# Differential attention in a two-block network on one Trainium2 core: combine the two maps between the next block's two maxima, scale one map to the other, compact the norm behind it

## The chip, the cores and the metric

The kernel is one program on 1 core of a Trainium2 chip. All arithmetic is float32. The metric is device time in microseconds (us) of one execution. TensorE does the matrix products, VectorE and ScalarE the work on their results, SyncE issues the loads from memory.

## The reference

Two network blocks run one after the other on 512 tokens of width 1024. The change lies in the second block's token mixer, in its differential attention, and in the norm behind it. Cut to that:

```
def diff_attention(q, k_all, v_all, lam):          # 4 heads, 2 maps each, head size 64
    s = jnp.einsum('bhmqd,bhmkd->bhmqk', q, k_all).astype(jnp.float32) * ATTN_SCALE
    pr = jax.nn.softmax(s, axis=-1)
    a = pr[:, :, 0] - lam * pr[:, :, 1]
    return jnp.einsum('bhqk,bhke->bhqe', a.astype(v_all.dtype), v_all)

def diff_post(o, p, lam_init):
    o = rmsnorm_2(o, p['subln_w'], SUBLN_EPS) * (1.0 - lam_init)
    return o.transpose(0, 2, 1, 3).reshape(B, T, H * e)
```

Each of 4 heads has two score maps of 512 queries by 768 keys (256 context tokens and the 512 own ones), a softmax each, their difference weighted by lam, a product with the values (768 by 128), and an RMS norm over the head's 128 outputs.

## The kernel before

**Around the change.** The program is a list of phases. Each engine runs its own part of every phase in order. At the end of a phase each engine waits until all others have ended it; in a phase marked `soft` TensorE alone does not wait. The phases that matter are, in order: `diff_projection` (makes Q, K, V), `diff_attention`, `diff_post` (the norm; next to it four 1 MB weight tiles for the next piece of the block's modulation vector are multiplied, `Adaptive.fills`: `products` and `turn` on TensorE, a copy on ScalarE, small sums on VectorE), `rwkv_projection` and `rwkv_loop`.

**Weights** come through a ring of four slots. SyncE issues the load of tile n when TensorE has finished with tile n-4. The four modulation tiles fill the ring during `diff_projection`. The first four tiles of `rwkv_projection` can thus be issued only when `products` is done. Behind them SyncE waits for the end of `diff_post` on all engines, then issues the masks and small matrices of the recurrence.

**diff_attention** works on 16 units, a head h and a block i of 128 queries. For unit u:

- TensorE makes the scores: for each map one product of 512 and one of 256 columns, with 64 rows of the array each (map 0 in rows 0 to 63, map 1 in rows 64 to 127). Map m has one area of PSUM, so the scores of u+1 in map m wait for the exponential of u in map m.
- VectorE takes the maximum of each map and negates it.
- ScalarE takes the exponential of each map with its row sum.
- VectorE inverts both sums, multiplies one by lam, scales map 1 (`tensor_scalar`), and combines (`scalar_tensor_tensor`), which gives the weighed block.
- TensorE turns the block with six transposes, ScalarE copies it out, and once per head TensorE multiplies by the values (12 instructions of 512 columns), and VectorE copies the result to MIX.

TensorE's order is scores(u), turns(u-1), and values(h-1) behind the turns of unit 4h+1. VectorE's order is combine(u-1), maximum(u, 0), maximum(u, 1). ScalarE's is exponential(u, 0), exponential(u, 1), copy(u-1).

**diff_post** squares all four heads' outputs at once (128x2048), sums them with a 128x128 matrix of equal entries (four products of 512 columns, so that each sum stands in all 128 rows), adds epsilon, takes the reciprocal and the root of 128x2048, and scales MIX. The first product of `rwkv_projection` ("lat") waits for the reciprocal, since it writes the PSUM banks of the sums.

Of the kernel before, what the change touches and what calls it, by code (L numbers as in the profile page):

```python
# [16 lines left out]
ALU = mybir.AluOpType  # L17
ACT = mybir.ActivationFunctionType
AX_X = mybir.AxisListType.X
# [121 lines left out]
def col(k, name, j=0):  # L141
    c = O_VEC + VCOL[name] + j
    return k.M[:, c:c + 1]
# [1681 lines left out]
D_LAM = D_P + 4 * T_ALL  # L1825
assert D_LAM + 256 <= WORDS

# [234 lines left out]
def diff_attention(k):  # L2062

    M = k.M
    Q, K, V = view(M, D_Q, 4, S), view(M, D_K, 4, T_ALL), view(M, D_V, TT, 512)
    MIX = view(M, A_MIX, KD, S)
    PT, PR = view(M, D_PT, 2, TT, S), view(M, D_P, 2, 2, T_ALL)
    small = view(M, O_SML, 2, 2, 2)
    units = [(h, i) for h in range(4) for i in range(4)]
    scored, maxed, raised, ready, turned, copied, valued, taken = (  # L2070
# [3 lines left out]
    TURN = 4  # L2074

    def values(pe, h):
        pe.wait_ge(copied, u0 + 4 * h + 4)
        if h >= 2:
            pe.wait_ge(taken, h0 + h - 1)
        for j in range(TT):  # L2080
            mm = pe.matmul(k.bank[6 + h % 2], V[:, j, h * P:(h + 1) * P], PT[:, h % 2, j, :], start=j == 0, stop=j == TT - 1)  # L2081
        mm.then_inc(valued, 1)

    def tensor(k, pe):
        for u in range(len(units) + 1):
            if u < len(units):
                h, i = units[u]
                for m in range(2):
                    if u >= 1:
                        pe.wait_ge(raised, m0 + 2 * u - 1 + m)  # L2090
                    r = slice(64 * m, 64 * m + 64)
                    pe.matmul(k.bank[2 * m], Q[r, h, i * P:(i + 1) * P], K[r, h, 0:512], start=True, stop=True)
                    pe.matmul(k.bank[2 * m + 1][:, :256], Q[r, h, i * P:(i + 1) * P], K[r, h, 512:768], start=True,
                              stop=True).then_inc(scored, 1)
            if u >= 1:
                v = u - 1
                h, i = units[v]
                pe.wait_ge(ready, v + 1)
                if v >= 1:
                    pe.wait_ge(copied, u0 + v)  # L2100
                for j in range(TT):
                    mm = pe.transpose(k.bank[TURN + j // 4][:, (j % 4) * P:(j % 4 + 1) * P],
                                      PR[:, v % 2, 0, j * P:(j + 1) * P], k.ident)
                mm.then_inc(turned, 1)
                if i == 1 and h >= 1:
                    values(pe, h - 1)
        values(pe, 3)

    def vector(k, dve):
        for u in range(len(units) + 1):  # L2110
            if u >= 1:
                v = u - 1
                h, i = units[v]
                sm, pr = small[:, v % 2], PR[:, v % 2]
                dve.wait_ge(raised, m0 + 2 * v + 2)
# [5 lines left out]
            if u < len(units):  # L2121
                for m in range(2):
                    dve.wait_ge(scored, m0 + 2 * u + m + 1)
                    k.dve.link(dve.tensor_reduce(small[:, u % 2, m, 0:1], score(m), AX_X, ALU.max))
                    dve.tensor_scalar(small[:, u % 2, m, 0:1], small[:, u % 2, m, 0:1], -1.0, None, ALU.mult).then_inc(maxed, 1)
            if u >= 1 and i == 3 and h >= 1:
                take(dve, h - 1)
        take(dve, 3)

    def take(dve, h):  # L2130
        dve.wait_ge(valued, h0 + h + 1)
        dve.tensor_copy(MIX[:, 4 + h, :], k.bank[6 + h % 2]).then_inc(taken, 1)

    def scalar(k, act):
        for u in range(len(units) + 2):
            if u < len(units):
                if u >= 2:
                    act.wait_ge(turned, t0 + u - 1)
                for m in range(2):
                    act.wait_ge(maxed, m0 + 2 * u + m + 1)  # L2140
                    act.activation(PR[:, u % 2, m, :], score(m), ACT.Exp, bias=small[:, u % 2, m, 0:1],
                                   accum_out=small[:, u % 2, m, 1:2]).then_inc(raised, 1)
            if u >= 1 and u - 1 < len(units):
# [3 lines left out]
                if h >= 2:  # L2147
# [3 lines left out]
                               ACT.Copy).then_inc(copied, 1)  # L2151

    return Phase("diff_attention", tensor=tensor, vector=vector, scalar=scalar)


def diff_post(k):

    M = k.M
    O = view(M, A_MIX, KD, S)[:, 4:8, :]
    SQ = view(M, D_PT, 4, S)  # L2160
    squared, summed, inv, rooted = (k.sem(f"diffpost_{x}") for x in ("squared", "summed", "inverted", "rooted"))
    k.diffpost_inverted = inv
    g = M[:, O_SML + 110:O_SML + 111]

    def scalar(k, act):
        act.activation(SQ, O, ACT.Square).then_inc(squared, 1)
        act.wait_ge(inv, 1)
        act.activation(SQ, SQ, ACT.Sqrt).then_inc(rooted, 1)

    def tensor(k, pe):  # L2170
        pe.wait_ge(squared, 1)
        for n in range(4):
            mm = pe.matmul(k.bank[n], k.means, SQ[:, n, :], start=True, stop=True)
        mm.then_inc(summed, 1)

    def vector(k, dve):
        dve.tensor_scalar(g, col(k, "subln_w_2"), 1.0 - LAM_INIT, None, ALU.mult)
        dve.wait_ge(summed, 1)
        k.dve.link(dve.tensor_scalar(SQ, k.psum[:, 0:4 * S].rearrange("p (a b) -> p a b", a=4), D / P, SUBLN_EPS,
                                     ALU.mult, ALU.add))  # L2180
        dve.reciprocal(SQ, SQ).then_inc(inv, 1)
        dve.wait_ge(rooted, 1)
        dve.scalar_tensor_tensor(out=O, in0=O, scalar=g, in1=SQ, op0=ALU.mult, op1=ALU.mult)

    return Phase("diff_post", tensor=tensor, vector=vector, scalar=scalar)
# [35 lines left out]
def rwkv_projection(k):  # L2221
# [47 lines left out]
    def sync(k, sp):  # L2269
# [3 lines left out]
        for s in k.phase_end.values():  # L2273
            sp.wait_ge(s, k.phase_index["diff_post"] + 1)
# [9 lines left out]
    def tensor(k, pe):  # L2284
        for n, (x, f) in enumerate(items):
# [4 lines left out]
            if n == 0:  # L2290
                pe.wait_ge(k.diffpost_inverted, 1)
            two = [k.bank[2 * pair(n)], k.bank[2 * pair(n) + 1]]
            if x == "lat":
# [5 lines left out]
                settle(k, pe, "diff_post")  # L2299
            else:  # L2300
# [3 lines left out]
                block_feature(pe, two[0][0:m, :], wt, c0, m, lambda q: A[:, q, :], KD).then_inc(k.half_done, 1)  # L2304
            if x == "k":
# [756 lines left out]
def second_block_phases(k, stop):  # L3062
# [7 lines left out]
    ph.append(beside(diff_post(k), mods, 1))  # L3070
    ph[-1].soft = True
# [118 lines left out]
```

## Time and profile before

| | |
|---|---|
| time, median of 3 runs | 2756.87 us (2756.48 to 2760.12) |
| time of the profiled execution | 2761.42 us |
| its span | 2759.6 us |
| TensorE matmul busy, of the span | 2532.8 us, 92% |
| VectorE busy | 1274.1 us, 46% |
| ScalarE busy | 518.4 us, 19% |
| granted TensorE clock, mean | 0.959 |
| chain that ended last, by engine | TensorE 86%, VectorE 8%, waits for issue 3%, ScalarE 2% |

The chain that ended last is followed back from the last instruction, at each step to what released it. A granted clock of 1.00 is 2.4 GHz and 0.50 is 1.2 GHz. A product of float32 shows as two TensorE instructions.

### The profile page before, as it was taken

What the parts mean: (1) busy time and instruction counts of PE and PEld (TensorE: products, weight loads), DVE (VectorE), ACT (ScalarE), POOL (GpSimd) and SP (SyncE); (2) the same over time, 40 slices, a digit from 0 to 9 for tenths busy, and PEclk for the clock granted to TensorE, in tenths of its full rate; (3) what the DMA queues carried; (4) which work ended last, traced back from release to release, by engine and by line L of the source; (5) the groups of instructions that cost most, each with busy time, mean ns of one, the idle gap of its engine ahead of it and who ended that gap; (6) DMA issues with size and microseconds to landing.
All of it is one profiled execution on the core that took longest, in us unless ns stands there. A gap on an engine that the chain in (4) does not pass through costs nothing.

```text
span 2759.6 us, 47682 instructions
## 1 busy us (share of the span) xinstructions
PE 2532.8 (92%) x20920; PEld 1907.0 (69%) x20920; DVE 1274.1 (46%) x2317; ACT 518.4 (19%) x1039; POOL 160.1 (6%) x118
## 2 busy tenths in 40 slices
PE   8989999999999999999999986997777789999997
PEld 4745888887555458888875643456677655888886
DVE  3235555523104345555332364445455534777623
ACT  2122110001014321100010141223333222222100
POOL 0000000000000000000000000004332300000000
PEclk9989999999999999999999978999999999999999
DMA  4323222233120032222342103100000023222132
GB/s 160 114 76 122 92 92 89 58 95 111 47 91 17 1 122 92 81 74 71 84 145 75 46 1 84 38 0 3 4 4 4 4 64 121 92 92 79 56 84 73
DMA packets 221175, 190.44 MB, mean 69 GB/s; under 512 B 8727, under 2 KB 219064, under 8 KB 220968
## 3 DMA queue, kind: packets, MB, share of 16 engines
q1 hardware_dynamic: 220674, 187.29, 22.0%
q8 instruction: 166, 2.72, 0.4%
q14 instruction: 41, 0.34, 0.0%
q10 hardware_dynamic: 294, 0.09, 0.0%
HBM read 185.25 MB, written 2.10 MB: 68 GB/s over the span
## 4 chain that ended last, share of the span: by engine, by line
PE 86%; DVE 8%; issue 3%; ACT 2%; POOL 1%; DMA 0%; SPq 0%; DVEq 0%; POOLq 0%; ACTq 0%
PE psum L1466 29%; PE psum L1676 14%; PE psum L512 12%; PE psum L542 5%; PE psum L2427 4%; PE psum L1097 4%; PE psum L2434 3%; PE psum L2972 2%; PE psum L1033 1%; PE psum L2081 1%; PE psum L2511 1%; DVE sbuf L2820 1%; PE psum L1076 1%; PE psum L325 1%; POOL sbuf L427 1%
## 5 line engine op out<-in xcount | busy, mean ns | idle before, releaser
L1466 PE MATMUL psum<-sbuf 128*128 128x256 f32 x3696 | 806.3, 382 | 3.6 <-DVE sbuf L476 1.9
L1466 PEld LDWEIGHTS psum<-sbuf 128*128 128x128 f32 x3696 | 707.6, 192 | 102.0 <-issue 4.3
L1676 PE MATMUL psum<-sbuf 128*128 128x256 f32 x1848 | 404.0, 381 | 11.1 <-DVE sbuf L1694 5.5
L1676 PEld LDWEIGHTS psum<-sbuf 128*128 128x128 f32 x1848 | 352.9, 191 | 61.8 <-DVE sbuf L1694 6.3
L512 PE MATMUL psum<-sbuf 128*128 128x512 f32 (+3 forms) x912 | 344.4, 537 | 4.0 <-DVEq L616 4.0
L512 PEld LDWEIGHTS psum<-sbuf 128*128 128x128 f32 (+2 forms) x912 | 172.0, 190 | 169.7 <-issue 157.6
L1550 DVE TENSOR_TENSOR sbuf<-sbuf,psum 128x256 f32<-128x256 f32 x462 | 178.0, 417 | 201.9 <-PE psum L1466 200.6
L2434 PE MATMUL psum<-sbuf 64*64 64x64 f32 x4992 | 204.7, 231 | 33.3 <-issue 20.9
L2427 PE MATMUL psum<-sbuf 64*64 64x64 f32 (+1 forms) x4544 | 178.3, 231 | 50.6 <-DVE sbuf L2798 31.7
L2434 PEld LDWEIGHTS psum<-sbuf 64*64 64x64 f32 x4992 | 179.3, 141 | 46.4 <-issue 40.4
L2427 PEld LDWEIGHTS psum<-sbuf 64*64 64x64 f32 x4544 | 162.6, 140 | 56.1 <-DVE sbuf L2798 32.8
L427 POOL TENSOR_TENSOR sbuf<-sbuf 128x512 f32<-128x512 f32 x30 | 37.8, 1279 | 1946.0 <-DVE sbuf L413 1945.8
L1712 DVE TENSOR_TENSOR sbuf<-sbuf,psum 128x256 f32<-128x256 f32 x84 | 34.2, 419 | 229.3 <-PE psum L1676 228.9
L542 PE MATMUL psum<-sbuf 128*128 128x256 f32 x640 | 139.7, 379 | 0.0
L542 PEld LDWEIGHTS psum<-sbuf 128*128 128x128 f32 x640 | 121.4, 190 | 19.2 <-issue 2.8
L2820 DVE TENSOR_TENSOR sbuf<-sbuf,psum 128x512 f32<-128x512 f32 (+1 forms) x120 | 73.0, 630 | 127.1 <-PE psum L2427 126.6
L1097 PE MATMUL psum<-sbuf 128*128 128x512 f32 x256 | 116.6, 605 | 0.0
L1486 ACT ACTIVATE sbuf<-sbuf 128x512 f32<-128x512 f32 x44 | 27.7, 630 | 399.7 <-DVE sbuf L1550 399.7
L1145 DVE TENSOR_REDUCE sbuf<-psum 128x1 f32<-128x256 f32 (+3 forms) x80 | 36.8, 460 | 121.8 <-PE psum L1045 70.5
L1097 PEld LDWEIGHTS psum<-sbuf 128*128 128x128 f32 x256 | 48.1, 195 | 53.1 <-issue 53.1
L1536 DVE TENSOR_TENSOR sbuf<-sbuf 128x512 f32<-128x512 f32 x66 | 44.5, 690 | 81.2 <-PE psum L1466 67.1
L2879 POOL TENSOR_TENSOR sbuf<-sbuf 128x512 f32<-128x512 f32 x60 | 74.3, 1274 | 68.2 <-DVE sbuf L2812 68.2
(268 smaller groups left out, 2421.6 us busy)
## 6 DMA issues: line engine op xcount, KB each, us to landing
sbuf<-in_w_mod_dram SPq DMA_DIRECT2D x24, 1024.0 KB, 5.1
sbuf<-in_w_ffn_gate_dram SPq DMA_DIRECT2D x22, 1024.0 KB, 5.5
sbuf<-in_w_ffn_up_dram SPq DMA_DIRECT2D x22, 1024.0 KB, 7.6
sbuf<-in_w_ffn_down_dram SPq DMA_DIRECT2D x32, 704.0 KB, 6.7
sbuf<-in_w_up_dram SPq DMA_DIRECT2D x22, 1024.0 KB, 7.4
sbuf<-in_w_out_dram SPq DMA_DIRECT2D x12, 1024.0 KB, 6.6
sbuf<-in_w_in_dram SPq DMA_DIRECT2D x12, 1024.0 KB, 6.2
sbuf<-in_w_down_dram SPq DMA_DIRECT2D x16, 704.0 KB, 6.1
```

Of the source, the lines that this page charges most:

```text
L427: pool.tensor_tensor(k.H[:, c, :], k.H[:, c, :], j.tmp[:, n % 3, :], ALU.add).then_inc(j.moved, 1)
L512: mm = pe.matmul(bank, w[:, q, c0:c0 + m], rhs(k0 + q), start=start and q == 0, stop=stop and q == kc - 1)
L542: mm = pe.matmul(bank, act_chunk(q), w[:, q, :], start=q == 0, stop=q == kc - 1)
L1097: mm = pe.matmul(bank_of(b), tiles[b // 2][:, q, (b % 2) * P:(b % 2) * P + P], MIX[:, q, :], start=q == 0, stop=q == KD - 1)
L1466: mm = pe.matmul(bank, w[:, q, :], rhs[:, q, :], start=q == 0, stop=q == 3)
L1550: dve.tensor_tensor(out, base, bank_of(u, p, t), ALU.add).then_inc(s["added"], 1)
L1676: mm = pe.matmul(bank_of(g, p), wt[:, q, :], rhs_of[p][:, q, :], start=q == 0, stop=q == UNITS - 1)
L2427: mm = pe.matmul(out[h], lhsT[h], rhs[h], start=start, stop=stop)
L2434: mm = pe.matmul(out[o], lhsT[h], rhs[h], start=start, stop=stop)
L2820: dve.tensor_tensor(xy, xy, new, ALU.subtract).then_inc(sems["xy"], 1)
L2879: pool.tensor_tensor(split(LOFF[lv]), split(GB[g % 2][:, :, 0, :]), both_level(lv), ALU.mult).then_inc(sems["loff"], 1)
L2972: mm = pe.matmul(block_bank(b), tiles[b // 2][:, q, (b % 2) * P:(b % 2 + 1) * P], MIX[:, q, :], start=q == order(b)[0], stop=q == order(b) ...
```

## The change

The edit touches `diff_attention`, `diff_post` and the start of `rwkv_projection`.

- VectorE's order for unit u becomes maximum(u, 0), combine(u-1), maximum(u, 1).
- The combination is no longer normalised by map 0's sum: ratio = lam * total0 / total1, and block = ratio * map1 - map0 (one small instruction with two multiplies and one large one). The output is thus scaled by -total0; the norm behind it takes that out again, with epsilon scaled by total0 squared (`floor`) and the gain's sign turned.
- The exponentials have three buffers in place of two: exponential(u) waits for turns(u-3) in place of turns(u-2).
- values(h-1) stands behind the turns of unit 4h in place of 4h+1, and uses one PSUM bank in place of two. VectorE's copy of its result moves from unit 4h+3 to 4h+2; behind it, in the same unit, ScalarE squares it, and TensorE sums the squares behind the turns of that unit (`diff_sum`, 16 short instructions of 128 columns). The last head's square and sum come at the phase's end and in `diff_post`.
- Sums, root and reciprocal of the norm are kept compact: 128 columns per head, 128x512 in all in place of 128x2048. `diff_spread` spreads them to 128 rows with products (4 heads, 8 instructions of 128 columns each), behind the "lat" products of `rwkv_projection`.
- `diff_attention` becomes soft. "lat" no longer waits for the reciprocal. TensorE's wait for the end of `diff_post` moves behind the next product ("gl"). SyncE's wait ahead of the masks is for the end of `diff_projection` in place of `diff_post`.

```
 def diff_attention(k):
+    PT, PR = view(M, D_PT, 2, TT, S), view(M, D_P, 3, 2, T_ALL)
...
+    def turns(pe, u):
+        pe.wait_ge(ready, u + 1)
+        if u >= 1:
+            pe.wait_ge(copied, u0 + u)
...
     def tensor(k, pe):
-        for u in range(len(units) + 1):
...
-                if i == 1 and h >= 1:
-                    values(pe, h - 1)
+        for u in range(N + 1):
+            if u < N:
+                scores(pe, u)
+            if u >= 1:
+                turns(pe, u - 1)
+                h, i = units[u - 1]
+                if i == 0 and h >= 1:
+                    values(pe, h - 1)
+                if i == 2 and h >= 1:
+                    diff_sum(k, pe, h - 1)
+        values(pe, 3)
...
     def vector(k, dve):
+        for u in range(N + 1):
+            if u < N:
+                maximum(u, 0)
             if u >= 1:
...
-                k.dve.link(dve.reciprocal(sm[:, :, 1:2], sm[:, :, 1:2]))
-                k.dve.link(dve.tensor_tensor(sm[:, 1, 1:2], sm[:, 1, 1:2], k.lam, ALU.mult))
-                k.dve.link(dve.tensor_scalar(pr[:, 1, :], pr[:, 1, :], sm[:, 1, 1:2], None, ALU.mult))
-                dve.scalar_tensor_tensor(out=pr[:, 0, :], in0=pr[:, 0, :], scalar=sm[:, 0, 1:2], in1=pr[:, 1, :],
-                                         op0=ALU.mult, op1=ALU.subtract).then_inc(ready, 1)
+                k.dve.link(dve.reciprocal(r, total[:, h, 1, i:i + 1]))
+                k.dve.link(dve.scalar_tensor_tensor(out=r, in0=total[:, h, 0, i:i + 1], scalar=k.lam, in1=r, op0=ALU.mult, op1=ALU.mult))
+                dve.scalar_tensor_tensor(out=pr[:, 0, :], in0=pr[:, 1, :], scalar=r, in1=pr[:, 0, :],
+                                         op0=ALU.mult, op1=ALU.subtract).then_inc(ready, 1)
+            if u < N:
+                maximum(u, 1)
             if u >= 1:
...
+                if i == 2 and h >= 1:
+                    take(dve, h - 1)
...
     def scalar(k, act):
-                if u >= 2:
-                    act.wait_ge(turned, t0 + u - 1)
+                if u >= 3:
+                    act.wait_ge(turned, t0 + u - 2)
...
+                if i == 2 and h >= 1:
+                    square(act, h - 1)
+        square(act, 3)
+def diff_sum(k, pe, h):
+    out = k.bank[7][:, h * P:(h + 1) * P]
+    pe.wait_ge(squared, h + 1)
+    column_sums(k, pe, out, SQ[:, h, :], True, False)
+    for t in range(4):
+        mm = pe.matmul(out[32 * t:32 * t + 32, :], floor[:, h, t:t + 1].broadcast_to([P, 32]), k.ident, start=False, stop=True)
+    mm.then_inc(summed, 1)
+def diff_spread(k, pe):
+    pe.wait_ge(inverted, 1)
+    for h in range(4):
+        spread_columns(k, pe, k.bank[4 + h], ROOT[:, h, :]).then_inc(spread, 1)
+def diff_post(k, mods):
     def scalar(k, act):
+        mods.scalar(k, act)
+        act.wait_ge(summed, 4)
+        act.activation(ROOT.rearrange("p a b -> p (a b)"), k.bank[7], ACT.Sqrt, scale=D / P).then_inc(rooted, 1)
     def tensor(k, pe):
+        products(k, pe)
+        diff_sum(k, pe, 3)
+        turn(k, pe)
     def vector(k, dve):
+        mods.vector(k, dve)
         dve.wait_ge(rooted, 1)
+        dve.reciprocal(ROOT, ROOT).then_inc(inverted, 1)
+        for h in range(4):
+            dve.wait_ge(spread, n0 + h + 1)
+            dve.scalar_tensor_tensor(out=O[:, h, :], in0=O[:, h, :], scalar=g, in1=k.bank[4 + h], op0=ALU.mult, op1=ALU.mult)
 def rwkv_projection(k):
-            sp.wait_ge(s, k.phase_index["diff_post"] + 1)
+            sp.wait_ge(s, k.phase_index["diff_projection"] + 1)
...
-            if n == 0:
-                pe.wait_ge(k.diffpost_inverted, 1)
...
-                settle(k, pe, "diff_post")
+                diff_spread(k, pe)
...
+            if x == "gl":
+                settle(k, pe, "diff_post")
```

## Rows read from the trace of the kernel before

**Rows 1.** Windows: attention, then the gap behind it (busy time and count per engine).

```profile
core 0: us, PE busy (x) PEld busy (x) DVE busy (x) ACT busy (x) POOL busy (x), PEclk, DMA share, GB/s
1571.00:1677.00 106.00, 88.33 (x268) 45.36 (x264) 66.41 (x131) 43.01 (x80) 0.00 (x0) 0.76 0.02 6
1677.90:1702.10 24.20, 7.62 (x80) 3.31 (x80) 16.45 (x4) 5.37 (x4) 0.00 (x0) 0.79 0.50 158
```

**Rows 2.** The maxima's line: duration min/median/max in ns, first and last start.

```profile
L2124 DVE TENSOR_REDUCE sbuf<-psum x32: 947/950/959, 1571.4 to 1661.9; 128x1 f32<-128x768 f32 x32
```

**Rows 3.** Timeline of one unit at clock 1.00 (start, duration, instruction, [idle before <- releaser]).

```profile
1592.48 0.95 DVE L2124 TENSOR_REDUCE sbuf<-psum 128x1 f32<-128x768 f32 x1
1593.71 0.90 ACT L2141 ACTIVATE sbuf<-psum,sbuf 128x768 f32<-128x768 f32 x1 [2.55 <-DVE sbuf L2125]
1594.76 1.12 PE L2092 MATMUL psum<-sbuf 64*128 64x512 f32 x2 [1.26 <-ACT sbuf L2141]
1595.73 0.17 DVE L2116 RECIPROCAL sbuf<-sbuf 128x2 f32<-128x2 f32 x1 [1.06 <-ACT sbuf L2141]
1595.93 0.38 PE L2093 MATMUL psum<-sbuf 64*128 64x256 f32 x1
1596.12 0.62 DVE L2118 TENSOR_SCALAR sbuf<-sbuf 128x768 f32<-128x768 f32 x1
1596.78 1.02 DVE L2119 SCALAR_TENSOR_TENSOR sbuf<-sbuf 128x768 f32<-128x768 f32 x1
1597.71 0.95 DVE L2124 TENSOR_REDUCE sbuf<-psum 128x1 f32<-128x768 f32 x1
1597.85 0.87 PE L2102 MATMUL psum<-sbuf 128*128 128x128 f32 x6 [0.55 <-DVE sbuf L2119]
```

**Rows 4.** Timeline: TensorE from 1600 us, at clock 0.50 until early in the last row.

```profile
1599.99 2.21 PE L2092 MATMUL psum<-sbuf 64*128 64x512 f32 x3 [1.26 <-ACT sbuf L2141]
1602.29 1.62 PE L2093 MATMUL psum<-sbuf 64*128 64x256 f32 x3
1603.84 1.54 PE L2102 MATMUL psum<-sbuf 128*128 128x128 f32 x6
1605.17 6.04 PE L2081 MATMUL psum<-sbuf 128*128 128x512 f32 x12
```

**Rows 5.** Windows of 5 us within the attention.

```profile
1595.00:1600.00 5.00, 3.19 (x15) 1.58 (x14) 4.00 (x8) 2.45 (x6) 0.00 (x0) 0.98 0.00 0
1600.00:1605.00 5.00, 5.00 (x14) 2.95 (x15) 3.87 (x8) 2.44 (x5) 0.00 (x0) 0.50 0.01 3
```

**Rows 6.** Timeline: turns with values behind them at clock 1.00; the last values.

```profile
1653.31 0.87 PE L2102 MATMUL psum<-sbuf 128*128 128x128 f32 x6 [0.55 <-DVE sbuf L2119]
1654.02 5.32 PE L2081 MATMUL psum<-sbuf 128*128 128x512 f32 x12
...
1668.68 8.49 PE L2081 MATMUL psum<-sbuf 128*128 128x512 f32 x12 [0.90 <-ACT sbuf L2149]
```

**Rows 7.** Timeline: the norm and the start of the next projection.

```profile
1683.68 3.63 PE L1905 MATMUL psum<-sbuf 128*2 128x256 f32 x64
1686.12 12.95 DVE L2181 RECIPROCAL sbuf<-sbuf 128x2048 f32<-128x2048 f32 x1
1687.33 4.36 SPq L113 DMA_DIRECT2D sbuf<-in_w_in_dram  x4
...
1702.16 12.20 PE L2297 MATMUL psum<-sbuf 128*32 128x256 f32 x64 [0.45 <-issue]
```

**Rows 8.** DMA issues: the "lat" tile, KB, us from issue to landing.

```profile
sbuf<-in_w_in_dram SPq DMA_DIRECT2D x1, 640.0 KB, 4.1
```

**Rows 9.** Timeline: compact column sums and one spread elsewhere in the kernel.

```profile
2738.62 0.42 PE L318 MATMUL psum<-sbuf 128*32 128x128 f32 x8 [0.67 <-ACT sbuf L361]
...
2740.52 1.16 PE L325 MATMUL psum<-sbuf 128*128 128x128 f32 x8 [1.48 <-DVE sbuf L389]
```

**Rows 10.** Groups by line: busy us, mean ns of one, idle before.

```profile
L2149 ACT ACTIVATE sbuf<-psum 128x768 f32<-128x768 f32 x16 | 12.8, 801 | 3.0 <-PE psum L2102 3.0
L462 ACT ACTIVATE sbuf<-sbuf 128x512 f32<-128x512 f32 x48 | 28.5, 626 | 35.9 <-POOL sbuf L427 29.9 <-PE psum L318 3.7 <-DVE sbuf L221 1.2
```

More of the change, by code:

```diff
@@ L2073, in diff_attention, with scores @@
     score = lambda m: k.psum[:, 1024 * m:1024 * m + T_ALL]
-    TURN = 4
+    TURN, VALUE = 4, 6
+    k.diffpost = squared, summed, rooted, inverted = [k.sem(f"diffpost_{x}") for x in ("squared", "summed", "rooted", "inverted")]
+    def scores(pe, u):
+        h, i = units[u]
+        for m in range(2):
+            if u >= 1:
+                pe.wait_ge(raised, m0 + 2 * u - 1 + m)
+            r = slice(64 * m, 64 * m + 64)
+            pe.matmul(k.bank[2 * m], Q[r, h, i * P:(i + 1) * P], K[r, h, 0:512], start=True, stop=True)
+            pe.matmul(k.bank[2 * m + 1][:, :256], Q[r, h, i * P:(i + 1) * P], K[r, h, 512:768], start=True,
+                      stop=True).then_inc(scored, 1)
@@ L2082, in values @@
         mm.then_inc(valued, 1)
     def tensor(k, pe):
-        for u in range(len(units) + 1):
[L2086 to L2094, printed above, removed]
+        for u in range(N + 1):
+            if u < N:
+                scores(pe, u)
+            if u >= 1:
+                turns(pe, u - 1)
[4 more added lines that the diff above has]
+                    diff_sum(k, pe, h - 1)
@@ L2109, in vector @@
-    def vector(k, dve):
-        for u in range(len(units) + 1):
-            if u >= 1:
[L2112 to L2115, printed above, removed]
-                k.dve.link(dve.reciprocal(sm[:, :, 1:2], sm[:, :, 1:2]))
-                k.dve.link(dve.tensor_tensor(sm[:, 1, 1:2], sm[:, 1, 1:2], k.lam, ALU.mult))
-                k.dve.link(dve.tensor_scalar(pr[:, 1, :], pr[:, 1, :], sm[:, 1, 1:2], None, ALU.mult))
-                dve.scalar_tensor_tensor(out=pr[:, 0, :], in0=pr[:, 0, :], scalar=sm[:, 0, 1:2], in1=pr[:, 1, :],
-                                         op0=ALU.mult, op1=ALU.subtract).then_inc(ready, 1)
[L2121 to L2127, printed above, removed]
+                r, pr = ratio[:, v % 2:v % 2 + 1], PR[:, v % 3]
@@ L2158, in diff_post @@
+def diff_post(k, mods):
     M = k.M
[L2159 to L2162, printed above, removed]
+    O, ROOT = view(M, A_MIX, KD, S)[:, 4:8, :], view(M, D_ROOT, 4, P)
+    _, summed, rooted, inverted = k.diffpost
+    spread, n0 = k.attention["spread"], k.attention_count["spread"]
     g = M[:, O_SML + 110:O_SML + 111]
+    products, _, turn = mods.tensor
@@ L2188, in load_masks @@
+    ph = Phase("diff_post", sync=mods.sync, tensor=tensor, vector=vector, scalar=scalar)
+    ph.soft = True
+    return ph
 def load_masks(k, sp):
@@ L3069, in second_block_phases @@
     mods = k.adaptive.fills(k)
-    ph.append(beside(diff_post(k), mods, 1))
-    ph[-1].soft = True
+    ph.append(diff_post(k, mods))
     ph += [rwkv_projection(k), rwkv_loop(k)]
```

79 lines of the change are left out of this document (41 added, 38 removed).

## The prediction

> **What bounds the kernel now.** I read the table of busy times first: TensorE is busy 92% of the span and makes 86% of the chain that ended last, so the end moves only by what TensorE gains or loses. Then the windows: the attention takes 106 us and the gap between it and the next projection 24.2 us, with TensorE 7.6 us busy in the gap [rows 1]. In the attention neither VectorE (66 of 106 us) nor ScalarE (43) is full, and the granted clock is 0.76 on average, a mixture of 1.00 and 0.50. So the length is set by a loop of waits, and I read the timeline of one unit for it [rows 3].
>
> The loop before: both maxima, exponential of map 1, combination, next maximum. A unit takes 1597.71 - 1592.48 = 5.23 us, of which VectorE idles 1.06 us for ScalarE. The first maximum starts at 1571.4, the last one at 1661.9 is of map 1, one slot (1.1 us) behind that of map 0: 89.4 us for 15 intervals [rows 2]. Twelve intervals of 5.23 are 62.8; the other three hold a product with the values and average 8.9 us.
>
> **The attention after.** The large scaling goes (0.62 us, 0.66 to the next start [rows 3]), and maximum(u+1, 0) fills VectorE's idle 1.06 us. If VectorE were the bound, a unit would take 5.23 - 1.06 - 0.66 = 3.5 us. But two other loops close.
>
> Map 0's own loop: maximum, exponential, scores. Maximum to exponential is 1.23 us, exponential to scores 1.05, scores of one map 1594.76 to 1596.31 and 0.04 to the maximum, 1.59 [rows 3]. That is 3.87 us.
>
> The loop through the turns: maximum(u+1, 0) now stands ahead of combine(u), so turns(u) start late, and scores(u+2, 0) stand behind them in TensorE's order. Maximum's slot 1.1 us (5.23 less 1.06 idle, 0.39, 0.66 and 0.93 for the steps of the combination, halved), two small steps 0.39, combination to turns 1.07 [rows 3], turns to what follows 0.71 [rows 6], scores 1.59: 4.86 us. This is the longest, so a plain unit gains 0.37 us at clock 1.00. At 0.50 the turns take 1.33 us (1603.84 to 1605.17) and map 0's scores 2.93 us (from 1599.99 to the end of its last instruction, the first in the group that starts at 1602.29, which I take as 0.63 of the group's 1.62 us) plus 0.04 [rows 4]: 2.56 + 1.33 + 2.97 = 6.86 us. Before, score products ran in the shadow of VectorE, and half clock cost a plain unit almost nothing; now each microsecond of TensorE is on the loop.
>
> Values stand in the same loop, between turns and scores: 5.2 us more at clock 1.00 [rows 6], 10.1 in all. Where they begin at 0.50 they take 6.0 us [rows 4]: 2.56 + 1.33 + 6.0 + 1.59 = 11.5. I take 11.1; three such intervals.
>
> The sum of squares stalls the loop twice more. Behind the turns of a unit with i = 2 TensorE waits for a square that ScalarE can make only behind exponential(u, 1) and copy(u-1) of the same unit. Map 1's maximum starts 1.1 + 0.39 + 0.93 = 2.42 us into the unit, its exponential at 3.65, the copy 0.9 later at 4.55 and takes 0.80, the square 0.63: 5.98 us [rows 3, 10]. VectorE's copy of the values ends in the exponential's shadow. The sums are two sets like the 0.42 us of [rows 9], partly overlapped: 0.6 us at clock 1.00, 1.0 at 0.50. With scores: 8.2 and 9.95 us. I take 9.4, since TensorE idles before it. Two such intervals; the third lies in the tail. The two small operations for epsilon (i = 3) are in a wait of VectorE and cost nothing; on the loop they would be 0.4 us three times.
>
> The first interval has no combination: 3.87. Sum of 15 at clock 1.00: 3.87 + 9 x 4.86 + 3 x 10.1 + 2 x 8.2 = 94.3. At 0.50: 3.87 + 9 x 6.86 + 3 x 11.5 + 2 x 9.95 = 120.0. How much is at which level is the largest unknown. The clock fell to 0.50 at 1599.6 us, after 5 us in which TensorE was 3.19 us busy [rows 5], and rose again within the values behind it, when TensorE had been busy without a break since 1600 (6.0 us for twelve instructions, against 5.2 at 1.00 [rows 4, 6]). At 1.00 the new loop has the same instructions in 4.86 us where the old one has them in 5.23, a share only 8% larger, and the stalls for the square leave idle stretches that the old one had not. At 0.50 it is no longer gapless, which delays the rise. I take four of the nine plain intervals at 0.50: 3.87 + 5 x 4.86 + 4 x 6.86 + 3 x 11.1 + 2 x 9.4 = 107.7, **18.3 us more** than 89.4. Bounds: +4.9 and +30.6.
>
> The page "TensorE: Matmul & The Clock Gate" of the Trainium skill, section "Why this matters for your kernels", holds that the full clock is kept as long as no long idle gap lies between bursts of products. By that rule the new loop, idle for at most 2.6 us at a time, would stay at 1.00 and the sum would be 94.3 in place of 107.7. This trace does not bear it out: the clock fell with no gap over 1.3 us before it [rows 3, 5]. It is the first rival below.
>
> **The tail.** Before, the last maximum of map 0 (1660.8) to the last values (1668.68) took 7.9 us, and the values 8.49 us, most of it at 0.50, since TensorE had waited [rows 2, 6]. After, the last turns wait behind the sums of head 2: 5.98 + 0.8, then turns 1.5 and copy 0.9: 9.2 us. **+1.3 us.** The values stay as long.
>
> **Behind the attention.** Before: values end at 1677.17, "lat" begins at 1702.16, 25.0 us, in which squares, sums, 2.3 us of scaling and a reciprocal of 12.95 us stand on the path [rows 6, 7]. After, `products` follow the values at once (0.45 us of issue, 3.63 us), and the "lat" tile is issued when they are done, as before at 1687.33 (1683.68 + 3.63), and lands 4.1 us later [rows 7, 8]: 8.2 us. **-16.8 us.** Sums of the last head (0.6), `turn` (0.4), root and the reciprocal of a quarter of the columns (an estimate from 12.95/4: 3.2 us) end at about 10 us, beneath the tile's landing and "lat". Without that cover they would be 2 us late. The four tiles' traffic could slow the first: at most until all have landed, some 7 us more.
>
> `diff_spread` is new on TensorE's path: 32 instructions; one head alone took 1.16 us, about 1.0 in a row [rows 9]. **+4.1 us** (3.4 to 4.6). ScalarE and VectorE cannot start on "lat" until they have scaled the heads, some 5 us after "lat" ends. "gl" and the first "k" cover this: 32 instructions of 512 columns and 16 of 256, by 0.43 us for 512 in the values [rows 6] some 17 us; were the cover gone, 5 us. "lat" at 12.2 us began at 0.50 before [rows 7] and may begin at 1.00: 0 to -1.6 us, I take -0.4. The masks are issued earlier, in SyncE's order behind the same four tiles; nobody waited for them, 0. The three exponential buffers remove no wait that ended an idle stretch in [rows 3], 0. The soft end of the phase is in the 8.2 us.
>
> Sum: +18.3 + 1.3 - 16.8 + 4.1 - 0.4 = +6.5 us. Against the profiled execution (2761.42 us, span 2759.6 with 1.8 us around it) 2767.9; that execution is 4.5 us above the median of the runs, so against the median 2756.87 + 6.5 = **2763.4 us**.
>
> **Rivals.**
>
> 1. The clock stays at 1.00 in the attention (faster). +4.9 + 0.8 - 16.8 + 4.1 - 0.4 = -7.4: 2749.5 us. For it: per time the new loop streams a little more than the old one. Against it: [rows 5]. It decides once fewer than two plain intervals and none of the stalls run at 0.50. Chance 0.20.
> 2. The clock stays at 0.50 outside the values: +30.6 + 1.3 - 13.1 = +18.8: 2775.7 us. For it: at 0.50 the new loop has gaps, the old one had none in the 5 us after 1600 [rows 5]. Against it: maps 0 and 1 overlap at 0.50, so that TensorE is still busy three quarters of the time. Chance 0.16.
> 3. The turns do not hold up the scores, so that map 0's own loop of 3.87 us binds: 10 x 3.87 + 3 x 9.1 + 2 x 7.2 = 80.4, -9.0 + 0.8 - 13.1 = -21.3: 2735.6 us. Against it: in TensorE's order the turns come first, and scores waited behind the values though their exponentials were done [rows 4]. Chance 0.07.
> 4. The gain behind the attention is lost in part because the tile lands late: +7 on the forecast, 2770.4 us. Against it: the row of 4.1 us was taken with the other three behind it [rows 8]. Chance 0.05.
>
> **The numbers.** The forecast's case has 0.52, with a range of its own from 2755 to 2772 for two to six plain intervals at 0.50. Faster or slower by 0.2% (5.5 us) is about what a measurement can tell from no change. Faster: rival 1 mostly (0.16), rival 3 (0.07), the forecast's edge (0.04). Same: 0.04 of rival 1, 0.20 of the forecast. Slower: 0.28 of the forecast, rivals 2 and 4: 0.49. The range reaches from within rival 1 to rival 2: 2747 to 2777 us.
>
> **What would show it.** First maxima of map 0 spaced 4.9 us at clock 1.00 and 6.9 at 0.50; turns 2.6 us after the first maximum; TensorE waiting for ScalarE's square three times, about 2.5 us each; the interval from first to last maximum 95 to 120 us with a granted clock near or below 0.76; "lat" 8 us behind the last values; no wait behind "gl". The forecast is wrong if units follow each other in under 4.5 us, if the clock in the attention stays above 0.9, or if "lat" starts more than 10 us after the values.

## The result, and the profile after

The changed kernel took 2779.57 us (median of 4 runs, 2776.72 to 2781.54) against 2758.49 us of the kernel before on the same chip (2756.48 to 2764.13): a ratio of 1.007, 95% interval 1.0056 to 1.0083. It is slower, by 21.1 us. Timed again later, with 6 runs beside 11 of the kernel before, it took 2770.88 us (2763.1 to 2781.89) against 2758.07: 1.0053 (1.0036 to 1.0071), or 12.8 us. The forecast was 6.5 us slower, 2763.4 us, with 2777 as the top of its range. The first measurement lies above that range, the second within it; the direction was right and the size two to three times too small.

Two windows of the kernel after, the attention from the first to the last maximum of map 0 and the gap behind it (stretch, length, busy time and count of each engine, granted clock, DMA share, GB/s). The second one compares with the second row of [rows 1]:

```profile
core 0: us, PE busy (x) PEld busy (x) DVE busy (x) ACT busy (x) POOL busy (x), PEclk, DMA share, GB/s
1569.20:1686.40 117.20, 82.68 (x269) 44.81 (x270) 52.19 (x110) 40.22 (x76) 0.00 (x0) 0.71 0.01 5
1703.30:1711.40 8.10, 4.37 (x88) 2.31 (x88) 2.98 (x8) 2.89 (x4) 0.00 (x0) 0.92 0.38 109
```

The first stretch in the kernel before:

```profile
1571.40:1660.90 89.50, 77.43 (x241) 40.40 (x242) 61.76 (x123) 39.52 (x74) 0.00 (x0) 0.77 0.02 6
```

VectorE has 9.6 us less to do, and the stretch is 27.8 us longer. A mean clock of 0.71 over 117.2 us is 68 us at 0.50 (the rest at 1.00); before it was 0.77 over 89.5 us, 41 us. Behind the attention the gap has shrunk from 24.2 us to 8.1 us.

Stage by stage, in the two profiled executions (2761.42 and 2779.73 us), with a second profiled execution of the changed kernel beside them (2763.10 us, the shortest of its six; experiment 8):

| stage | before | after | difference | forecast | after, second |
|---|---|---|---|---|---|
| start of the first maximum (code not touched) | 1571.4 | 1569.2 | -2.2 | 0 | 1566.3 |
| first to last maximum of map 0 | 89.4 | 117.2 | +27.8 | +18.3 | 115.0 |
| last maximum to the last values | 7.8 | 9.4 | +1.6 | +1.3 | 9.3 |
| the last values | 8.5 | 7.4 | -1.1 | 0 | 6.9 |
| values' end to "lat" | 25.0 | 8.2 | -16.8 | -16.8 | 8.1 |
| "lat" | 12.2 | 13.2 | +1.0 | -0.4 | 10.5 |
| `diff_spread` | 0 | 3.7 | +3.7 | +4.1 | 3.7 |
| `rwkv_loop` (not touched) | 385.1 | 392.1 | +7.0 | 0 | 381.4 |
| end of `rwkv_loop` to the end (not touched) | 522.5 | 519.9 | -2.6 | 0 | 522.4 |

The touched stages together cost 16.2 us, against 6.5 forecast; stages with the same instructions before and after add the other 2 us of 18.3. In the second execution the touched stages cost 10.6 us, and the recurrence is 3.7 us shorter than before.

Who waits for whom in the stretch of the attention, in the kernel after (engine, line waited at, releaser: us in total, times, longest):

```profile
DVE sbuf L2124 <- PE psum L2088: 63.3, 15, 9.4
PEld psum L2096 <- DVE sbuf L2137: 36.1, 14, 3.3
PE psum L2096 <- DVE sbuf L2137: 28.0, 14, 2.6
...
PE psum L318 <- ACT sbuf L2178: 4.2, 2, 2.4
```

and in the kernel before:

```profile
DVE sbuf L2116 <- ACT sbuf L2141: 14.7, 15, 1.1
PEld psum L2093 <- issue: 13.8, 43, 0.5
DVE sbuf L2124 <- PE psum L2093: 12.2, 4, 4.5
PE psum L2092 <- ACT sbuf L2141: 10.2, 8, 2.4
```

VectorE's wait for ScalarE's exponential, once a unit, is gone, as meant. In its place VectorE waits 15 times for scores, 63.3 us in all, and TensorE 14 times for the combination, 28.0 us. They wait for each other: scores stand behind the turns, the turns behind the combination, and the combination now behind the maximum of those scores.

Timeline of the kernel after, a unit at clock 0.50 and the values behind it (start, duration, instruction, idle before and releaser):

```profile
1593.15 0.96 DVE L2124 TENSOR_REDUCE sbuf<-psum 128x1 f32<-128x768 f32 x1 [3.43 <-PE psum L2088]
1594.65 1.02 DVE L2137 SCALAR_TENSOR_TENSOR sbuf<-sbuf 128x768 f32<-128x768 f32 x1
1595.73 1.54 PE L2096 MATMUL psum<-sbuf 128*128 128x128 f32 x6 [2.01 <-DVE sbuf L2137]
1597.20 2.68 PE L2087 MATMUL psum<-sbuf 64*128 64x512 f32 x4
1599.07 1.66 PE L2088 MATMUL psum<-sbuf 64*128 64x256 f32 x4
1600.23 0.96 DVE L2124 TENSOR_REDUCE sbuf<-psum 128x1 f32<-128x768 f32 x1 [3.23 <-PE psum L2088]
1604.15 7.11 PE L2104 MATMUL psum<-sbuf 128*128 128x512 f32 x12
1611.18 1.14 PE L2087 MATMUL psum<-sbuf 64*128 64x512 f32 x4
1612.14 0.60 PE L2088 MATMUL psum<-sbuf 64*128 64x256 f32 x4
1612.77 0.96 DVE L2124 TENSOR_REDUCE sbuf<-psum 128x1 f32<-128x768 f32 x1 [8.96 <-PE psum L2088]
1614.28 1.02 DVE L2137 SCALAR_TENSOR_TENSOR sbuf<-sbuf 128x768 f32<-128x768 f32 x1
1615.35 0.88 PE L2096 MATMUL psum<-sbuf 128*128 128x128 f32 x6 [2.60 <-DVE sbuf L2137]
1616.16 1.12 PE L2087 MATMUL psum<-sbuf 64*128 64x512 f32 x2
1617.75 0.96 DVE L2124 TENSOR_REDUCE sbuf<-psum 128x1 f32<-128x768 f32 x1 [1.40 <-PE psum L2088]
...
1623.63 0.65 PE L318 MATMUL psum<-sbuf 128*32 128x128 f32 x8 [2.42 <-ACT sbuf L2178]
1637.34 7.57 PE L2104 MATMUL psum<-sbuf 128*128 128x512 f32 x12
1673.17 6.73 PE L2104 MATMUL psum<-sbuf 128*128 128x512 f32 x12
```

The reader can follow the loop: maximum at 1593.15, turns 2.58 us later, scores 1.47 behind them, next maximum at 1600.23: 7.08 us at clock 0.50. At 1.00 it is 1612.77 to 1617.75, 4.98 us, with the same 2.58 us in front. The row at 1623.63 is one of the stalls of `diff_sum`, and the last two are the values of the next two heads.

All 15 intervals between maxima of map 0, in us, V with the values, S with a sum: 3.90, 7.01, 6.03, 7.01, 7.08, **12.54 V**, 4.98, **9.85 S**, 5.82, **13.01 V**, 7.01, **9.47 S**, 6.69, **11.82 V**, 4.98. Before: 5.23 to 5.33 for the plain ones, and 9.78, 8.91 and 7.69 with values. In the second profiled execution of the changed kernel: 3.90, 7.02, 6.07, 7.01, 7.08, **10.13 V**, 5.66, **9.85 S**, 7.08, **11.50 V**, 5.63, **9.85 S**, 7.08, **11.54 V**, 5.59.

Behind the attention, in the kernel after (this answers to [rows 6, 7]):

```profile
1695.81 7.43 PE L2104 MATMUL psum<-sbuf 128*128 128x512 f32 x12 [0.90 <-ACT sbuf L2169]
1703.61 3.63 PE L1907 MATMUL psum<-sbuf 128*2 128x256 f32 x64 [0.37 <-issue]
1707.26 4.38 SPq L113 DMA_DIRECT2D sbuf<-in_w_in_dram  x4
1709.80 3.35 DVE L2230 RECIPROCAL sbuf<-sbuf 128x512 f32<-128x512 f32 x1 [0.83 <-ACT sbuf L2219]
1711.44 13.23 PE L2347 MATMUL psum<-sbuf 128*32 128x256 f32 x64 [3.23 <-DMA sbuf<-in_w_in_dram]
1724.59 3.84 PE L325 MATMUL psum<-sbuf 128*128 128x128 f32 x32
1728.27 17.35 PE L512 MATMUL psum<-sbuf 128*96 128x512 f32 x48
```

"lat" waits for its tile, issued behind `products`, and no longer for the reciprocal, which has shrunk from 12.95 to 3.35 us and ends beneath "lat". "gl" follows the spread without a break.

### The profile page after: what moved, and what is told of

The parts are those of the page before. It is cut to its first block, busy times and chain, and to the rows that moved or that the text cites. A ratio compares the mean times of both kernels' runs of the same rounds, so it can differ in the third digit from the quotient of the medians.

```text
span 2777.9 us, 47859 instructions
## 1 busy us (share of the span) xinstructions
PE 2543.6 (92%) x21008; PEld 1919.1 (69%) x21008; DVE 1253.8 (45%) x2311; ACT 517.3 (19%) x1042; POOL 160.1 (6%) x118
## 4 chain that ended last, share of the span: by engine, by line
PE 87%; DVE 7%; issue 3%; ACT 2%; POOL 1%; DMA 1%; DVEq 0%; POOLq 0%; ACTq 0%; SPq 0%
PE psum L1466 29%; PE psum L1676 14%; PE psum L512 12%; PE psum L542 5%; PE psum L2479 4%; PE psum L1097 4%; PE psum L2486 3%; PE psum L3024 2%; PE psum L2104 1%; PE psum L2087 1%; PE psum L1033 1%; PE psum L2563 1%; PE psum L325 1%; DVE sbuf L2872 1%; PE psum L1076 1%
## 5 line engine op out<-in xcount | busy, mean ns | idle before, releaser
L1676 PE MATMUL psum<-sbuf 128*128 128x256 f32 x1848 | 403.8, 381 | 11.1 <-DVE sbuf L1694 5.5
```

What stands on the lines that cost most here:

```text
L1676: mm = pe.matmul(bank_of(g, p), wt[:, q, :], rhs_of[p][:, q, :], start=q == 0, stop=q == UNITS - 1)
```

## The experiments

**Theory A**: the time is lost in the loop that the new order of VectorE closes through TensorE's order (maximum, combination, turns, scores). The clock at 0.50 and the stall for the square only make that loop dearer. **The rival**: the order is harmless, and the loss is the clock itself, or the new sums, or something behind the attention. Each edit below is to the kernel after where no other is named. "The stretch" is the one from the first to the last maximum of map 0 in the profile.

### 1. VectorE's old order alone

```
         for u in range(N + 1):
-            if u < N:
-                maximum(u, 0)
             if u >= 1:
...
             if u < N:
+                maximum(u, 0)
                 maximum(u, 1)
```

> The changed kernel with VectorE's order alone put back: combination of the last unit, then both maxima. All else stays changed (one scaling, three exponential buffers, placement of values and sums, compact norm). Theory A (the loop maximum, combination, turns, scores is what lengthened the attention): that loop is gone, a plain unit takes about 4.6 us at clock 1.00 and 5.3 at 0.50 in place of 5.0 and 7.1, first to last maximum of map 0 about 86 us in place of 117, and the kernel ends some 10 us before the kernel before (ratio 0.996). Theory B (the clock alone: the stalls for the square and the new placement starve TensorE, order does not matter): still over 105 us, ratio above 1.002.

2747.44 us (6 runs) against 2757.16: 0.9967 (0.9955 to 0.9978). The stretch:

```profile
1567.60:1658.90 91.30, 74.72 (x270) 38.64 (x271) 54.33 (x113) 40.59 (x76) 0.00 (x0) 0.79 0.02 6
```

One engine's order of three operations is worth 24 to 26 us in the stretch (91.3 against 115.0 to 117.2), and the rest of the change, on its own, makes the kernel faster. It does so behind the attention, since the stretch itself is still 1.9 us longer than the 89.4 us of the kernel before. The waits in this stretch have lost TensorE's wait for the combination, and VectorE's for scores is down from 63.3 us:

```profile
DVE sbuf L2124 <- PE psum L2088: 22.5, 10, 5.6
DVE sbuf L2133 <- ACT sbuf L2160: 14.1, 15, 1.1
...
PE psum L318 <- ACT sbuf L2177: 4.8, 2, 2.8
```

The stretch came out longer than the 86 us that I had worked out: plain units took 4.64 to 4.72 us (two of them 5.17), but the two with a sum took 8.92 and 8.47, and one of the three with values, in which the clock was at 0.50, took 10.84 in place of 7.69. The two sums are what experiments 2 and 5 look at.

### 2. The sum one unit later

```
-                if i == 2 and h >= 1:
+                if i == 3 and h >= 1:
                     diff_sum(k, pe, h - 1)
```

> The changed kernel with TensorE's sums of squares one unit later (behind the turns of i = 3), where the square has long been made. Theory A with the stall sized as predicted: two intervals lose 2 to 3 us each and the tail about 1, so first to last maximum 111 to 113 us in place of 117, ratio to before about 1.005. Theory B (the stalls also drag the clock down between values): without them plain units stay at 1.00 longer, under 105 us, ratio near 1.000.

2770.54 us against 2757.16: 1.0051 (1.0034 to 1.0068). The two stretched intervals fell from 9.85 and 9.47 to 6.13 and 6.35, and part came back in those behind them (8.04 and 7.80, which now hold the sum). TensorE no longer waits for the square. The stretch is 4.5 to 6.7 us shorter than with the change as it is, a little more than the 4 to 6 us expected:

```profile
1567.60:1678.10 110.50, 81.35 (x269) 44.11 (x270) 52.15 (x110) 40.33 (x76) 0.00 (x0) 0.74 0.01 5
```

So the stall is real, but it is a small part, and the kernel stays slower than before. In total time this run alone cannot be told from the second timing of the changed kernel.

### 3. Products that do nothing, to hold the clock

```
             if u >= 1:
+                for _ in range(4):
+                    pe.matmul(k.bank[7][:, 384:512], k.ident, K[:, 0, 0:128], start=True, stop=True)
                 turns(pe, u - 1)
...
                 if i == 2 and h >= 1:
+                    for _ in range(8):
+                        pe.matmul(k.bank[7][:, 384:512], k.ident, K[:, 0, 0:128], start=True, stop=True)
                     diff_sum(k, pe, h - 1)
```

> The changed kernel with idle work for TensorE: four products of 128 columns into an unused part of a bank ahead of each unit's turns, and eight ahead of the sums. It is all extra, no result is used. It separates the clock from the order. Theory A (each microsecond of TensorE is on the loop, so half clock costs 2 us a unit): with the clock at 1.00 plain units take 4.9 to 5.1 us and first to last maximum comes down from 117 to 95 to 100 us; ratio to before about 1.000. Rival (the loop is set by VectorE and ScalarE, clock or not): no change, 115 us or more. If the filling itself delays the turns, units at 0.50 get longer, not shorter.

2753.65 us (10 runs) against 2757.16: 0.9989 (0.9979 to 0.9998). The added products write columns that nothing reads. The stretch:

```profile
1567.00:1668.30 101.30, 87.72 (x413) 55.02 (x414) 52.20 (x111) 40.49 (x76) 0.00 (x0) 0.92 0.02 6
```

The granted clock is 0.92 in place of 0.71, and the stretch 14 to 16 us shorter. Six of the nine plain units took 4.98 or 5.05 us and the other three 5.54 to 5.81, those with a sum 8.04, those with values 10.13, 12.14 and 12.19: at clock 1.00 the forecast's own figures were 4.86, 8.2 and 10.1. The stretch is just above the 95 to 100 us expected. Most of what is over lies in two stretches where the clock was at 0.50 after all. There the filler took about 2.1 us, and the turns stood behind it without waiting for the combination.

### 4. The order crossed, so that the turns are off the loop

TensorE: scores(u, 0), turns(u-2), values or sum, scores(u, 1). ScalarE: exponential(u, 0), copy(u-2), exponential(u, 1). VectorE keeps the new order. The sum is made one unit later, as in experiment 2.

```
         for u in range(N + 2):
             if u < N:
                 scores(pe, u, (0,))
             if u >= 2:
                 turns(pe, u - 2)
...
             if u < N:
                 scores(pe, u, (1,))
```

> The changed kernel with turns really one step behind: TensorE's order scores(u, 0), turns(u-2), scores(u, 1); ScalarE copies the turned block of u-2 between its two exponentials; sums of squares one unit later. VectorE's new order stays. Theory A: the turns leave the loop, map 0's own loop of 3.9 us binds at clock 1.00 and about 5.3 at 0.50; first to last maximum 75 to 85 us, the kernel ends 15 to 22 us before the kernel before (ratio 0.992 to 0.995). Rival (three works on TensorE fill a unit, or the interleaved maximum itself is slow): over 95 us, no gain on before.

2736.34 us against 2757.16: 0.9922 (0.9905 to 0.9939).

```profile
1571.00:1650.10 79.10, 71.11 (x268) 37.14 (x268) 52.92 (x110) 38.89 (x73) 0.00 (x0) 0.85 0.02 7
```

A plain unit in this kernel's timeline. The combination of one unit (L2139) and the scores of the next no longer wait for each other; the turns at 1589.23 belong to the unit before the last:

```profile
1585.46 0.95 DVE L2126 TENSOR_REDUCE sbuf<-psum 128x1 f32<-128x768 f32 x1
1586.63 1.12 PE L2087 MATMUL psum<-sbuf 64*128 64x512 f32 x2 [0.36 <-ACT sbuf L2159]
1587.06 1.02 DVE L2139 SCALAR_TENSOR_TENSOR sbuf<-sbuf 128x768 f32<-128x768 f32 x1
1588.22 0.96 DVE L2126 TENSOR_REDUCE sbuf<-psum 128x1 f32<-128x768 f32 x1
1589.23 0.87 PE L2096 MATMUL psum<-sbuf 128*128 128x128 f32 x6
1589.33 0.96 DVE L2126 TENSOR_REDUCE sbuf<-psum 128x1 f32<-128x768 f32 x1
```

From 1585.46 to 1589.33 is 3.87 us, which is map 0's own loop of the forecast (maximum, exponential, scores: 3.87 us). This is the loop that the order of the change could have had. Against experiment 2, which has the later sum but not the crossed order, the stretch is 31.4 us and the kernel 34 us shorter. The whole stretch is 79.1 us; rival 3 of the prediction, in which this loop binds, had 80.4. That the two are so near is in part luck: of the twelve intervals without values three took 3.87 to 3.90 us and the others 4.10 to 5.90 (the clock was at 0.50 for 24 us), while the values' intervals (8.51, 7.45, 7.45) were shorter than the rival's 9.1 and no unit stalled for a sum. Timed again the kernel took 2736.86 us against 2758.07, 0.992 (0.9905 to 0.9936), with a stretch of 79.12 us:

> The kernel with turns one step behind and between the two score products (as e4), timed again beside its filled version: ratio 0.992 again.

### 5. The old order and the later sum together

The edits of experiments 1 and 2 in one kernel.

> VectorE's old order and the sums of squares one unit later, all else as changed: both faults taken out together. e1 had intervals of 8.9 and 8.5 us where the sums wait and 4.7 elsewhere. Theory A: these two become about 4.7, first to last maximum of map 0 83 to 85 us, ratio to before about 0.994. Rival (the stall is hidden again by something else in this order): as e1, 91 us, 0.997.

2739.4 us against 2757.63: 0.9935 (0.9917 to 0.9953). The stretch is 82.2 us (83 to 85 expected):

```profile
1568.60:1650.80 82.20, 72.14 (x272) 37.65 (x272) 54.29 (x113) 40.55 (x76) 0.00 (x0) 0.83 0.02 6
```

Against experiment 1 the stretch is 9 us and the kernel 8 us shorter, by the place of the sum alone: 6.5 us in the two intervals of the sums, and 3.1 in the values' interval that had run at 0.50 and now took 7.69. Under the new order the same step gave 4.5 to 6.7 us.

This kernel also shows how little the new order of VectorE is worth. With the old order and the later sum the stretch is 82.2 us and the ratio 0.9935 (0.9917 to 0.9953); with the new order and TensorE's order crossed to suit it, 79.1 us and 0.9922 (0.9905 to 0.9939). The 3 us show in the stretch, and in the whole time the two can't be told apart.

### 6. The new order alone, in the kernel before

The kernel before, with maximum(u, 0) ahead of the combination of u-1 and nothing else changed:

```
+            if u < len(units):
+                maximum(u, 0)
             if u >= 1:
...
             if u < len(units):
-                for m in range(2):
...
+                maximum(u, 1)
```

> The kernel before with one part of the change alone: maximum(u, 0), combination(u-1), maximum(u, 1) on VectorE; two-step combination, placement and norm as before. Theory A: the loop through the turns closes with 0.66 us more in it than in the change, 5.6 us at clock 1.00 and 7.7 at 0.50, first to last maximum 105 to 118 us in place of 89, ratio 1.006 to 1.010, as much as the whole change loses. Rival (the loss comes from placement and stalls): under 95 us, ratio under 1.002.

2799.06 us against 2757.63: 1.0148 (1.0125 to 1.017). I had expected 1.006 to 1.010 and a stretch of 105 to 118 us; it is 122.5:

```profile
1568.00:1690.50 122.50, 85.38 (x240) 49.52 (x240) 59.39 (x119) 39.55 (x74) 0.00 (x0) 0.65 0.01 4
```

A unit of it at clock 0.50 takes 7.61 us, 0.5 to 0.6 more than in the changed kernel. The large scaling of map 1 (0.62 us) is still part of the combination and now lies on the loop: from the maximum to the turns it is 3.18 us in place of 2.58.

```profile
1594.25 0.96 DVE L2112 TENSOR_REDUCE sbuf<-psum 128x1 f32<-128x768 f32 x1 [3.43 <-PE psum L2093]
1597.43 1.54 PE L2102 MATMUL psum<-sbuf 128*128 128x128 f32 x6 [2.61 <-DVE sbuf L2126]
1601.86 0.96 DVE L2112 TENSOR_REDUCE sbuf<-psum 128x1 f32<-128x768 f32 x1 [3.44 <-PE psum L2093]
```

The order alone costs more than the whole change does. The size of a unit was as expected (7.7 us at 0.50). The miss is of the same kind as the forecast's: 85.3 of the 122.5 us ran at 0.50.

### 7. The filler in the kernel before

```
+                for _ in range(4 if i else 0):
+                    pe.matmul(k.bank[6 + h % 2][:, 384:512], k.ident, K[:, 0, 0:128], start=True, stop=True)
                 pe.wait_ge(ready, v + 1)
```

> The kernel before with idle work for TensorE, four products of 128 columns into a free bank ahead of the turns of three units in four. A control for the filled run: is the clock worth as much where TensorE is off the loop? Theory A: plain units stay at 5.2 us whatever the clock, only the values behind the turns get shorter, first to last maximum 86 to 89 us, ratio 0.998 to 1.000. Rival (a higher clock shortens this stage in any order by 15 us): under 80 us.

2759.43 us (10 runs) against 2757.63: 1.0009 (0.9996 to 1.0023), no difference.

```profile
1568.30:1658.30 90.00, 76.92 (x321) 45.09 (x321) 61.60 (x122) 39.77 (x74) 0.00 (x0) 0.91 0.02 6
```

The granted clock rose from 0.77 to 0.91 and the plain units stayed at 5.24 us. The stretch is 0.6 us longer, where I had expected 86 to 89 us. Two of the values' intervals fell to 8.01 us (from 9.78 and 8.91), but the third rose from 7.69 to 10.61: there the clock was at 0.50, and the filler took 2.07 us ahead of the turns. So in the kernel before the clock is not what sets the length of a plain unit, and in the changed kernel it is worth 14 to 16 us of the stretch. With experiment 1 this parts the two theories: the order alone makes the loop, and the clock at 0.50 lengthens the plain units only where turns and scores lie on such a loop.

### 8. The changed kernel again

No edit; one execution, and then more.

> The changed kernel once more, for a second profile. The first had 68 of 117 us at clock 0.50 between first and last maximum. If the clock's share is the kernel's own: 60 to 75 us at 0.50 and 113 to 119 us again. If it is chance: 107 us, as forecast, is within reach.

> The changed kernel again, timed in five rounds. The single run of e8 took 2764.6 us, the four runs behind the verdict 2776.7 to 2781.5; between the two profiles the attention differs by 2 us and the recurrence behind it by 13 us (392.1 and 379.3), a stage whose instructions the change does not touch. If the first four runs stand for the kernel: ratio 1.0065 to 1.008 again. If they were on the slow side of that stage's spread: 1.004 to 1.006, 2768 to 2774 us, as the stage times of the attention, tail and norm alone give (+16).

One execution took 2764.59 us; the timed one 2770.88 us as told above, 1.0053 (1.0036 to 1.0071). Both profiles have a stretch of 115.0 us:

```profile
1566.30:1681.30 115.00, 82.11 (x269) 45.05 (x270) 52.20 (x110) 40.55 (x76) 0.00 (x0) 0.68 0.01 5
```

The loss in the attention thus repeats within 2 us, and most of it is again at the lower clock: 73 us at 0.50 in both, 68 in the first profile. That is inside the 60 to 75 us and 113 to 119 us that I had set for a share that is the kernel's own. What differs between executions is mostly elsewhere: `rwkv_loop` took 392.1 us in the first profile and 379.3 and 381.4 in these two, in code that the change does not touch.

### 9. Crossed order with filler

Experiment 4 with two products that do nothing in each unit:

```
             if u < N:
+                for _ in range(2 if u else 0):
+                    pe.matmul(k.bank[7][:, 384:512], k.ident, K[:, 0, 0:128], start=True, stop=True)
                 scores(pe, u, (1,))
```

> The same with two idle products of 128 columns ahead of scores(u, 1), from the second unit on. Theory A: map 0's own loop has the scores in it, so a higher clock still helps, plain units 3.9 to 4.3 us, first to last maximum 72 to 76 us in place of 79, ratio about 0.990. Rival: TensorE is now so full that 0.43 us of extra work per unit costs as much as the clock gives, no difference from e10.

2727.7 us against 2758.07: 0.9895 (0.9883 to 0.9908), the fastest version of all, 30 us below the kernel before. But not for the reason given: I had expected a stretch of 72 to 76 us, and it is as long as without filler:

```profile
1568.50:1647.40 78.90, 71.28 (x328) 42.41 (x328) 53.07 (x111) 38.90 (x73) 0.00 (x0) 0.94 0.02 7
```

The clock is 0.94 in place of 0.85 and the stretch has not followed, as in experiment 7. The medians differ by 9 us and the two profiled executions by 5.4; of these 2.6 lie ahead of the attention and 3.7 behind `rwkv_loop`, in the same code. Where the filler's gain comes from, if all of it is the filler's, stays open.

## Why the prediction came out as it did

**The mechanism.** The forecast's loop through the turns was there with its sizes: 2.58 us from maximum to turns (forecast 2.56), 3.90 us for the first interval (3.87), 4.98 us for a unit at clock 1.00 (4.86), 7.01 to 7.08 us at 0.50 (6.86). TensorE waited three times for the square, 2.42, 1.75 and 1.83 us, where I had said about 2.5. Experiments 1, 4 and 6 show that the order causes it. Rival 3, that the turns would not hold up the scores, described what experiment 4 made and the change did not.

**The step that failed** is the term "four of the nine plain intervals at 0.50", with the three intervals of the values at 11.1 us. The nine plain intervals sum to 56.6 us where the term had 51.7. Four of them ran wholly at 0.50, three more partly (6.03, 5.82, 6.69), and only two at 1.00, in length about as much as 5.7 at 0.50; that is 3.5 of the 4.9 us, and the rest is the 0.1 to 0.2 us by which each unit was dearer than worked out. The values' intervals sum to 37.4 against 33.3 us. All three began at 0.50, and the values took 7.11, 7.57 and 6.73 us. I had the 6.04 of [rows 4], in which TensorE had been busy for 5 us before them and the clock rose 1.4 us after their start. In the new loop it had waited 2.1, 0.8 and 2.3 us ahead of the turns, and the clock rose 3.5, 4.6 and 2.8 us after the values' start. I named that delay in the prediction and gave it no price. The sums' intervals were 19.3 against 18.8. Together 9.5 us, which is 117.2 less 107.7.

The second profiled execution shows which part of this is the kernel's own. Its stretch is 115.0 us, 7.3 over the forecast. The plain intervals are as far off as before (58.2 against 51.7 us: five wholly at 0.50, four partly, none wholly at 1.00) and the sums too (19.7 against 18.8), but the values' intervals sum to 33.2, since the clock was at 1.00 or rose sooner. The wrong share of the plain units repeats; the 4.1 us of the values depended on when the clock changed.

The bounds (94.3 and 120.0) held for the sum, though not term by term: 12.54, 13.01 and 11.82 us are all above the 11.5 that I took as the most for an interval with values. Nothing in the trace of before could set the share between the bounds but [rows 5]. From that row the choice should have leaned to the upper bound: the clock had fallen there after 5 us with TensorE 3.19 us busy, and the new loop at 1.00 was to be almost the same.

**The bound at clock 1.00** (94.3 us) was sound: the fillers of experiment 3 brought most plain units to 4.98 us, the sums to 8.04 and one interval of the values to 10.13, and the stretch to 101.3 at a clock of 0.92. With these sizes in every interval it would be 95.2 us.

**The tail**: +1.6 against +1.3. The last values took 7.4 us, not 8.5, of which 4.1 us at clock 0.50 against 6.2 before; the forecast had left them as they were.

**Behind the attention**: -16.8 us, as forecast. `products`, the tile's landing, the short reciprocal beneath it, no wait behind "gl": all were as described. Rival 4, a late tile, did not come. `diff_spread` took 3.7 us (forecast 4.1), and "lat" took 13.2 us in the first and 10.5 in the second profile, around the 11.8 assumed.

**Rival 1**, the clock at 1.00 throughout, did not come: 68 of 117.2 us ran at 0.50. The rule beside it, of the page "TensorE: Matmul & The Clock Gate" of the Trainium skill, section "Why this matters for your kernels", keeps the full clock as long as no long idle gap lies between bursts. This trace does not agree: TensorE's longest wait in the stretch was 2.6 us, and the clock was at 0.50 for more than half of it. **Rival 2**, 0.50 outside the values, gave 2775.7 us, the nearest of all cases to the first measurement, but two plain units ran wholly and three partly at 1.00, and the values cost more than it allowed.

**What carried the first median over the range** was not in the change alone. With the forecast's own base of 2756.87 us, 16.2 us for the touched stages give 2773.1 us, inside the range. With the 10.6 us of the second profile it would be 2767.5. In the first profile the rest lies in untouched stages, `rwkv_loop` above all (+7.0 us, and -3.7 in the second). The range had no term for it. The other three executions behind the first median were not profiled, so that this is not shown for them, and why `rwkv_loop` differs stays open.

## What to carry to other kernels

Before an operation is moved into another engine's idle time, write down each engine's order and look for a circle: here an idle of 1.06 us on VectorE was filled, and TensorE, which executes in order, was drawn into a loop of 5 to 7 us. If the operation is to be moved all the same, move what waits for it in the other engines' orders too: with the turns one unit further back, the same order of VectorE gave 3.87 us a unit at its best and a kernel 0.8% faster than before. But compare with leaving the order alone: the old order with the later sum gave 0.65%, and the difference between the two is within the noise. When a loop through TensorE has waits in it, price it at both clocks, and do not give the higher one the larger share unasked: here 58% to 64% of the stretch ran at 0.50.

## What the runs showed of the hardware

- Products that compute nothing made the changed kernel faster: four of 128 columns in each unit's wait, and eight ahead of each sum, took the granted clock from 0.71 to 0.92, and the time from 2770.9 or 2779.6 to 2753.65 us. Where TensorE is not on the loop they did not change the time (experiment 7). Where the clock was at 0.50 in spite of them, they took about 2.1 us and stood in front of the turns.
- The granted clock and the time vary between executions of the same code. `rwkv_loop` with identical instructions took 392.1 us at a mean clock of 0.90 in one profile of the changed kernel and 379.3 and 381.4 at 0.92 in the others, and six runs of the changed kernel spread over 2763.1 to 2781.9 us.
- The scores of the two maps, in rows 0 to 63 and 64 to 127 of the array, overlap when both can start at once. Behind the values at clock 1.00 the eight instructions of both maps took 1.56 us (1611.18 to 1612.74 in the timeline above), and map 0's four alone, at 1616.16, took 1.55. At 0.50 both maps took 3.5 us (1597.20 to 1600.7). In a plain unit at 1.00, where map 1's exponential ends later, the maps come one behind the other.
